# Gated linear attention in a two-layer hybrid block: its small products head by head instead of in pairs

**Profiler page.** How to read it: one execution, slowest core, us unless ns; L and a number is a source line. 1 busy time by engine, 2 the same in 40 slices (tenths; PEclk the granted TensorE clock), 3 DMA queues, 4 the chain that set the end, 5 groups by cost and what they waited for, 6 DMA issues and landing times. The chain is left out here.

```text
span 2747.7 us, 42220 instructions
## 1 busy us (share of the span) xinstructions
PE 2490.3 (91%) x17542; PEld 1595.6 (58%) x17542; DVE 1043.4 (38%) x2285; ACT 684.3 (25%) x1346; POOL 87.6 (3%) x145
## 2 busy tenths in 40 slices
PE   5999999999998499998999879999899868999997
PEld 3888877776776334443444469787677643433432
DVE  4536354344862312322222465545358321111112
ACT  3521232222622112111121253234236210111101
POOL 1000100000000000000100000010000000000000
PEclk9999999999998599999999989999999979999999
DMA  5111554255623299796988511142216259999996
GB/s 208 55 47 40 172 195 149 88 192 185 213 88 122 89 348 367 304 389 265 364 343 344 199 49 47 57 105 82 65 58 198 88 208 409 409 409 410 410 409 273
DMA packets 241825, 580.68 MB, mean 211 GB/s; under 512 B 11462, under 2 KB 120240, under 8 KB 240624
## 3 DMA queue, kind: packets, MB, share of 16 engines
q1 hardware_dynamic: 232160, 550.21, 53.6%
q0 software_dynamic: 9488, 27.90, 3.2%
HBM read 554.94 MB, written 23.13 MB: 210 GB/s over the span
## 5 line engine op out<-in xcount | busy, mean ns | idle before, releaser
L1324 PE MATMUL ps<-arena 128*32 128x512 f32 x2304 | 342.9, 603 | 6.7 <-issue 6.7
L935 PE MATMUL ps<-h_hi,m_lo 128*128 128x512 f32 (+1 forms) x1152 | 345.5, 371 | 1.7 <-DVE arena L2048 1.7
L1325 PE MATMUL ps<-arena 128*32 128x512 f32 x768 | 342.5, 603 | 0.0
L908 PE MATMUL ps<-m_lo,h_hi 128*128 128x256 f32 (+1 forms) x1248 | 234.8, 290 | 6.1 <-DVE m_lo L2021 3.9
L935 PEld LDWEIGHTS ps<-h_hi,m_lo 128*128 128x128 f32 x1152 | 207.9, 190 | 53.6 <-issue 17.0
L1324 PEld LDWEIGHTS ps<-arena 128*32 128x32 f32 x2304 | 93.2, 111 | 227.4 <-issue 225.8
L908 PEld LDWEIGHTS ps<-m_lo,h_hi 128*128 128x128 f32 x1248 | 197.8, 196 | 14.2 <-issue 10.2
L935 PE MATMUL ps<-h_lo,m_lo 128*128 128x512 f32 (+1 forms) x576 | 205.0, 356 | 0.0
L1461 PE MATMUL ps<-arena 128*64 128x512 f32 x832 | 187.2, 597 | 11.7 <-DMA arena<-in_moe_w_up 8.6
L908 PE MATMUL ps<-m_lo,h_lo 128*128 128x256 f32 (+1 forms) x624 | 178.1, 285 | 0.0
L908 PE MATMUL ps<-h_hi,m_lo 128*128 128x512 f32 (+1 forms) x512 | 143.4, 357 | 11.4 <-DVE h_lo L2124 10.6
(11 more groups left out here) (367 smaller groups left out, 4361.1 us busy)
## 6 DMA issues: line engine op xcount, KB each, us to landing
arena<-in_moe_w_down SPq DMA_DIRECT2D x120, 1024.0 KB, 10.3
arena<-in_moe_w_gate SPq DMA_DIRECT2D x116, 1024.0 KB, 10.5
arena<-in_moe_w_up SPq DMA_DIRECT2D x116, 1024.0 KB, 11.7
ring<-in_w_in SPq DMA_DIRECT2D x42, 1024.0 KB, 5.3
arena<-in_ada_w SPq DMA_DIRECT2D x40, 1024.0 KB, 5.4
mix_spill<-arena POOLq DMA_DIRECT2D x48, 256.0 KB, 2.5
x_sb<-in_moe_w_gate SPq DMA_DIRECT2D x12, 1024.0 KB, 14.1
oT<-in_moe_w_up SPq DMA_DIRECT2D x12, 1024.0 KB, 16.1
```

The lines of the kernel that those rows point to most:

```text
L908: last = mm(to, stationary, moving, start=at == 0 and k == 0, stop=at == 2 and k == KD - 1)
L935: last = mm(to, w[:, k, cols], h[:, k, seg], start=n == 0 and k == 0, stop=n == 2 and k == KD - 1)
L1324: mm(ps[r][32 * b:32 * b + 32, :], c_xg[:, k, j, 32 * b:32 * b + 32], w, start=k == 0, stop=k == KD - 1)
L1325: last = mm(ps[r][96:128, :], c_xg[:, k, j, 32 * r:32 * r + 32], up[:, kk, 512:1024], start=k == 0, stop=k == KD - 1)
```

**Starting point.**

- time, median of 3 runs: 2748.33 us (2744.67 to 2749.53)
- the profiled execution, its own time: 2749.53 us
- span of its profile: 2747.7 us
- mean granted TensorE clock: 0.958 of full speed
- PE (TensorE matmul) busy: 2490.3 us, 91%
- PEld (TensorE weight load) busy: 1595.6 us, 58%
- DVE (VectorE) busy: 1043.4 us, 38%
- ACT (ScalarE) busy: 684.3 us, 25%

**Task.**

```python
    q_dec = qf * jnp.exp(b)
    k_dec = kf * jnp.exp(-b)
    k_to_end = kf * jnp.exp(b_last - b)
    mask = jnp.tril(jnp.ones((C, C), dtype=bool))
    a = jnp.where(mask, jnp.einsum('bhntd,bhnsd->bhnts', q_dec, k_dec), 0.0)
    o_intra = jnp.einsum('bhnts,bhnsv->bhntv', a, vf)
    kv_chunk = jnp.einsum('bhnsd,bhnsv->bhndv', k_to_end, vf)
    decay = jnp.exp(b_last[:, :, :, 0, :])

    def step(s, inp):
        dec, kv = inp
        return dec[..., None] * s + kv, s

    s_fin, s_prev = lax.scan(step, s0, (jnp.moveaxis(decay, 2, 0), jnp.moveaxis(kv_chunk, 2, 0)))
    o_inter = jnp.einsum('bhntd,bhndv->bhntv', q_dec, jnp.moveaxis(s_prev, 0, 2))
    o = (o_intra + o_inter).reshape(B, H, T, dv)
```

**Patch.** Three places. In `chunk_states`, TensorE now forms the products of all four heads for one direction, signals VectorE, works on its projection steps, and then does the other direction; before, the loop over heads had the two directions inside it. In `gla_outputs` the unit is one head instead of two: scores of one head, projection steps, and then the values of the head before it; each tile's outputs of four heads go to one bank (`ps[2]` or `ps[3]`, by turns), where two banks held two heads each before. The products of a head with the states run over the chunk `c` outside and the direction `d` inside, all on the 64 rows of that head. VectorE masks one head at a time, and ScalarE copies two neighbouring heads at once. Data and number of products are the same.

```diff
--- before.py
+++ after.py
@@ -1037,18 +1037,17 @@
                 pe.wait_ge(ke_tok_ok, before("ke_tok_ok", l) + 8)
                 pe.wait_ge(z_dve, before("z_dve", l) + 8)
                 for i in range(KV_STEPS):
-                    if i >= 2:
-                        pe.wait_ge(state_ok, before("state_ok", l) + 2 * (i - 2) + 2)
-
-                    for h in range(H):
-                        for d in range(2):
-                            c = order(d)[i]
-                            t, r = c // 2, C * (c % 2)
-                            last = mm(ps[4 + 2 * d + i % 2][64 * (h % 2):64 * (h % 2) + 64, tile(h // 2)],
+                    for d in range(2):
+                        c = order(d)[i]
+                        t, r = c // 2, C * (c % 2)
+                        bank = ps[4 + 2 * d + i % 2]
+                        if i >= 2:
+                            pe.wait_ge(state_ok, before("state_ok", l) + 2 * (i - 2) + d + 1)
+                        for h in range(H):
+                            last = mm(bank[64 * (h % 2):64 * (h % 2) + 64, tile(h // 2)],
                                       ke_tok[r:r + C, d, t, 64 * h:64 * h + 64], g_v[r:r + C, t, h * DV:(h + 1) * DV],
                                       start=True, stop=True)
-                    last.then_inc(kv_up, 2)
-                    for d in range(2):
+                        last.then_inc(kv_up, 1)
                         for job, k in beside_states(l, i, d):
                             n = first_job(l, "og") + job
                             if k == 0:
@@ -1061,33 +1060,32 @@
                 jobs_done(pe, l, "og")
                 pe.wait_ge(state_ok, before("state_ok", l) + 2 * KV_STEPS)
 
-                def scores(k):
-
-                    t, j = tiles[k // 2], k % 2
-                    if k:
-                        pe.wait_ge(a_ok, before("a_ok", l) + 2 * k)
+                def scores(u):
+                    t, h = tiles[u // H], u % H
+                    r = 64 * (h % 2)
+                    if u >= 2:
+                        pe.wait_ge(a_ok, before("a_ok", l) + u - 1)
                     for d in range(2):
-                        for e in range(2):
-                            r = slice(64 * e, 64 * e + 64)
-                            last = mm(ps[e][:, tile(d)], kd[r, d, j, tile(t)], qd[r, d, j, tile(t)], start=True, stop=True)
-                    last.then_inc(a_up, 2)
-
-                def values(k):
-
-                    ti, j = k // 2, k % 2
-                    t = tiles[ti]
-                    if j == 0 and ti:
-                        pe.wait_ge(go_copied, before("go_copied", l) + 2 * ti)
-                    pe.wait_ge(a_ok, before("a_ok", l) + 2 * k + 2)
-                    for e in range(2):
-                        h = 2 * j + e
-                        mm(ps[2 + e][:, tile(j)], a_sum[:, e, :], g_v[:, t, h * DV:(h + 1) * DV], start=True, stop=False, skip_group_check=True)
-                    for d in range(2):
-                        for e, c in ((0, 0), (1, 1), (0, 1), (1, 0)):
-                            r = slice(64 * e, 64 * e + 64)
-                            last = mm(ps[2 + e][C * c:C * c + C, tile(j)], qd[r, d, j, t * P + C * c:t * P + C * c + C],
-                                      states[r, d, 2 * t + c, j, :], start=False, stop=True, skip_group_check=True)
-                    last.then_inc(go_up, 2)
+                        last = mm(ps[u % 2][:, tile(d)], kd[r:r + 64, d, h // 2, tile(t)], qd[r:r + 64, d, h // 2, tile(t)],
+                                  start=True, stop=True)
+                    last.then_inc(a_up, 1)
+
+                def values(u):
+                    ti, h = u // H, u % H
+                    t, r = tiles[ti], 64 * (h % 2)
+                    o = ps[2 + ti % 2][:, tile(h)]
+                    if h == 0 and ti >= 2:
+                        pe.wait_ge(go_copied, before("go_copied", l) + 2 * (ti - 1))
+                    if h:
+                        pe.wait_ge(go_up, before("go_up", l) + u)
+                    pe.wait_ge(a_ok, before("a_ok", l) + u + 1)
+                    mm(o, a_sum[:, u % 2, :], g_v[:, t, h * DV:(h + 1) * DV], start=True, stop=False,
+                       skip_group_check=True)
+                    for c in range(2):
+                        for d in range(2):
+                            last = mm(o[C * c:C * c + C, :], qd[r:r + 64, d, h // 2, t * P + C * c:t * P + C * c + C],
+                                      states[r:r + 64, d, 2 * t + c, h // 2, :], start=False, stop=True, skip_group_check=True)
+                    last.then_inc(go_up, 1)
 
                 def turn(ti):
                     pe.wait_ge(go_ok, before("go_ok", l) + ti + 1)
@@ -1097,13 +1095,15 @@
                         last = tr(ps[6 + ti % 2][:, tile(h)], g_o[:, ti % 2, h, :], ident)
                     last.then_inc(goT_up, 1)
 
-                for k in range(2 * len(tiles)):
-                    scores(k)
-                    products_beside_gla(l, 2 * k)
-                    values(k)
-                    products_beside_gla(l, 2 * k + 1)
-                    if k > 2 and k % 2:
-                        turn(k // 2 - 1)
+                n = H * len(tiles)
+                for u in range(n + 1):
+                    if u < n:
+                        scores(u)
+                        products_beside_gla(l, u)
+                    if u >= 1:
+                        values(u - 1)
+                    if u > H and u % H == 3:
+                        turn(u // H - 1)
                 turn(len(tiles) - 1)
                 pe.wait_ge(goT_ok, before("goT_ok", l) + len(tiles))
 
@@ -1885,8 +1885,9 @@
                     act.wait_ge(go_up, before("go_up", l) + H * ti + H)
                     if ti >= 2:
                         act.wait_ge(goT_up, before("goT_up", l) + ti - 1)
-                    for e in range(2):
-                        do(g_o[:, ti % 2, e:H:2, :], ps[2 + e][:, 0:256].rearrange("p (a b) -> p a b", a=2), ACT.Copy).then_inc(go_copied, 1)
+                    for pair in range(2):
+                        do(g_o[:, ti % 2, 2 * pair:2 * pair + 2, :], ps[2 + ti % 2][:, 256 * pair:256 * pair + 256].rearrange("p (a b) -> p a b", a=2),
+                           ACT.Copy).then_inc(go_copied, 1)
 
                 def roots(ti):
                     act.wait_ge(go_ms, before("go_ms", l) + ti + 1)
@@ -2482,7 +2483,7 @@
                     dve.wait_ge(a_up, before("a_up", l) + u + 1)
                     link(v.tensor_tensor(a_mask[:, u % 2, :], ps[u % 2][:, 0:256], tri, ALU.mult))
                     if u >= 2:
-                        dve.wait_ge(go_up, before("go_up", l) + 2 * (u // 2))
+                        dve.wait_ge(go_up, before("go_up", l) + u - 1)
                     v.tensor_tensor(a_sum[:, u % 2, :], a_mask[:, u % 2, 0:P], a_mask[:, u % 2, P:2 * P], ALU.add
                                     ).then_inc(a_ok, 1)
 
@@ -2504,9 +2505,7 @@
 
                 for u in range(H * NQ[l]):
                     ti, h = u // H, u % H
-                    if u % 2 == 0:
-                        masked(u)
-                        masked(u + 1)
+                    masked(u)
                     for name, i in ended_beside_gla(l, u - 1):
                         copied(l, name, i, ps[4 + (first_job(l, name) + i) % 2])
                     if h == 0 and ti >= 2:
```

**After the run.** Change in run time: +1.6%.

The changed kernel takes 2792.09 us (median, 2789.05 to 2794.28) against 2748.72 us: a ratio of 1.016, 95% interval 1.0142 to 1.0178, some 43 us slower.

The account below looks back on a forecast made before the run. TensorE was taken to bound both GLA stages. Terms of +28, +11, +2 and +13 us summed to +54 us, less about 4 us of idle time given back, for about 2796 us, range 2772 to 2820.

Parts of the forecast that it names:

- price of 0.11 us an instruction: Both GLA stages: each TensorE instruction that overlaps nothing takes about 0.11 us, estimated from four full-array ones in 0.54.
- Products with the states: GLA outputs: one head's eight instructions form a chain, about 1.0 us, where two heads took 0.60; +28 us.
- allowance of 10 us: GLA outputs, products with the states: if c=1 overlaps c=0, the forecast time is some 10 us less.
- Its rival: Both GLA stages: products on the same rows overlap anyway, looser waits return about 6 us; 2742 us, faster 0.04.
- Scores: GLA outputs: four instructions in a chain, about 0.60 us a head against 0.64 for two; +11 us.
- Mask times values: GLA outputs: mask-times-values products keep their number but start twice as often; +2 us.
- Chunk states: Chunk states: 22 groups split by direction, about 0.60 us each against 0.60 for both; +13 us.
- Waits: Both layers: later mask wait, second output bank and earlier state update give back only idle time, say 4 us.

**Why the prediction was right, and where its terms were off.**

**What the loss is.** The change does the same small products in twice as many groups, each filling half of TensorE's array, and TensorE is the engine that sets the time there: it is busy for 93.1 of the 97.5 us of the first layer's outputs. A quarter of the array is one half of its rows with one half of its columns. Groups of eight instructions on two quarters take 0.59 us where groups of sixteen on four took 0.60; four scores on one row half take 0.63 us where eight on both took 0.64. These groups make about 41 of the 44.8 us that the stretches lost. With the chunk states alone put back in the changed kernel, their two stretches returned from 52.28 and 40.80 us (first and second layer) to 43.92 and 32.40, the outputs stayed at their longer times, and the kernel took 2778.02 us. The granted clock is 1.00 in these stages before and after, but for the last wait of the changed kernel's outputs, in which it falls (0.79 on the mean of 4.1 us in the second layer), so the clock has no part in this.

**The rule that the runs bear out.** The parts of the array work side by side, and a group lasts as long as the part with the most instructions: about 0.11 us for each, plus about 0.17 us fixed. Sixteen on four quarters, 0.60 us; eight on two, 0.59; eight on four, 0.37; four on two, 0.37: four in the fullest part give about 0.6, two give 0.37. These are only two points, but the products on the whole array give the same 0.11 us: two instructions take 0.32 us and four 0.54, with 0.10 us fixed. Eight on four quarters were measured in the kernel before with its chunk states cut in two by pairs of heads. Four on two quarters were measured in the changed kernel with one direction's products with the states left out: half the instructions in the same number of groups, and 8.8 us less in the outputs. The order of issue hardly matters: with the products of the kernel before issued part by part, so that neighbours mostly share rows, it took 2745.14 us, no slower than the 2747.38 us beside it. The Trainium skill, "TensorEngine Tiling (Array Packing)", under Key Properties of its Tiling Modes, says that different tiles can work in parallel and that a change of the tiling mode drains TensorE. The trace agrees with the first by these group times. The gap of 0.17 us in the weight loads behind a group of 64x64 products is in line with the second, but no run separates a drain from another fixed cost.

**How much is lost overlap and how much is the number of groups.** Cutting the chunk states of the kernel before in two by pairs of heads, which keeps all four quarters busy, cost 7.6 us in those stretches; cutting them by direction, as the change does, cost 16.8 us. The difference, 9.2 us, is lost overlap across the row halves. For the outputs no run makes this cut, and what follows is an estimate: two heads take 2 x 3.79 us from head to head now, and took 6.35 before, 1.23 us more. Four instructions in a chain where two chains of four ran side by side before add about 0.43 us (9.2 us over 22 steps is 0.42, and two instructions more or less are 0.59 - 0.37 = 0.22) to the scores and as much to the products with the states, 0.86 of the 1.23; the rest is fixed cost of more groups. Over 20 pairs of heads that is 17 and 7 us. In all, by this estimate, lost overlap is about 26 us of the 44.8, more groups about 15, and a longer wait, told below, about 4.

**Step by step.** The prediction was 2796 us, 2772 to 2820, because one head at a time fills less of the array. That TensorE bounds these stages and that the loss passes on to the end held: 44.8 us in the stretches, 43.7 us in the span. The sum of the terms was +54 us less 4 us of waits given back. That makes 2798 us from 2748; the prediction wrote 2796. The time came to 2792.09. Its price of 0.11 us an instruction was right, though it does not follow from the row it was read from, four in 0.54 us, which is 0.135 each; the 0.32 us of two and the 0.54 us of four give it.

- Products with the states, priced at +28 us: +12. This is the step that was furthest off. It took the eight instructions of a head for one chain, since the two chunks c=0 and c=1 of a tile use the same 64 rows, and put a head at 1.0 us. They use different column halves, and those run side by side: two chains of four, 0.59 us a head, 40 x 0.59 - 20 x 0.60 = 11.6 us. The trace before already held it: sixteen instructions in 0.60 us on two row halves and two column halves can only be four at a time. The prediction used this for the chunk states and not here, and named an overlap of c=0 and c=1 only as an allowance of 10 us, where its own prices give 40 x (1.0 - 0.6) = 16 us. Its rival, that products on the same rows overlap anyway, was thus half true: they do across column halves, and not within one quarter.
- Scores, +11: 0.63 us for four instructions, 40 x 0.63 - 20 x 0.64 = 12.4 us. Right.
- Mask times values, +2: 40 x 0.32 - 20 x 0.54 = 2.0 us. Right.
- Chunk states, +13: 16.8. The groups were priced rightly, at 0.60 us for the measured 0.59; left out was the 0.19 us that the projection steps between them lose when they are cut once more, 22 x 0.19 = 4 us.
- Waits, 4 us given back by the looser waits for the mask, the outputs' bank and the states: instead 4.3 us more. The 3.7 us in which TensorE stood idle in the first layer before were 2.7 us of waits for VectorE's normalisation ahead of transpositions and 1.0 us for its last results behind them; none was a wait that the change loosens. The change moves the values of a head behind the next head's projection steps, so that behind the last head nothing is left to do while VectorE normalises the last tile. In both kernels 5.0 us pass from the last products with the states to the last transposition; before, projection steps and the transposition of the tile before stood in them. The wait went from 1.9 and 1.6 us to 4.3 in each layer, and one of 0.8 us went away. With the last projection steps put back behind the last products it fell to 2.3 and 2.0 us, and the outputs took 3.9 us less.

The errors are 16 us too much for the products with the states, 4 us too little for the chunk states, 1 us too little for the scores and 8 us the wrong way for the waits. They partly cancel, so it is partly luck that the total came out 4 us off. The measured terms add up to 47 us, 2 us more than the stretches lost; about 1 us of that is that the projection steps beside a pair of heads take 4.50 us now and took 4.57 before, and the rest is open.

**What to carry to other kernels.**

Price a group of small matmuls by the fullest part of the array, not by its number of instructions: list which row half and which column half each product uses, count what falls on each, and add a fixed cost for each group that is set between work of another layout. Splitting work into finer pieces only pays if something waits for the first piece; here TensorE waited for almost nothing, and finer pieces took its overlap away. When steps are moved ahead to cover a wait, look at the last pass of the loop: what they covered there is now bare.

**What the runs showed that I had not expected.**

- Two chains that share their 64 rows but use different column halves run side by side even when all of one is issued before the other: eight instructions of one head's products with the states in 0.59 us, all of c=0 ahead of c=1, and sixteen issued part by part in 0.61.
- A cut costs time in the large products beside it too: 27 projection instructions took 3.43 us in one piece and 3.62 in two. At each piece's start the first pair takes 0.34 us where later ones take 0.24, and the last instruction ahead of a group takes 0.21 us where others take 0.12.
- After the idle time of 4.3 us the last four transpositions run at half the clock. The granted clock over them is 0.50 (1.2 GHz) in the changed kernel (first row, second layer) and 1.00 (2.4 GHz) before (second row), where TensorE had stood idle for 1.6 us:

```profile
1827.10:1828.30 1.20, 1.12 (x4) 0.72 (x4) 0.98 (x3) 0.00 (x0) 0.00 (x0) 0.50 0.00 0
...
1784.09:1785.00 0.91, 0.65 (x4) 0.41 (x4) 0.91 (x3) 0.00 (x0) 0.00 (x0) 1.00 1.08 343
```

Their group takes 1.12 us where it took 0.66, and the next projection step starts 1.96 us behind them instead of 1.65. These 0.3 us in each layer lie behind the four stretches. The clock fell during the wait (0.79 on the mean from 1823.00 to 1827.10 us). The kernel before goes down too, a little later, in the projection steps behind: 0.62 from 1785.00 to 1787.00 us and 0.53 in the next two.
